# Alternating gate and query blocks, a later first turn, and constant transposes between two stages of an encoder kernel

### What does this kernel compute?

```python
D_MODEL, SEQ, CHUNK = 2048, 1024, 64
MLA_HEADS, MLA_NOPE, MLA_ROPE, MLA_V = 16, 128, 64, 128
Q_RANK = KV_RANK = 512

def mla_layer(x, norm_g, w_in, q_norm_g, w_uq, kv_norm_g, w_ukv,
              qn_g, qr_g, kn_g, kr_g, w_o, cos, sin):
    B, S, _ = x.shape
    h = rmsnorm(x, norm_g)
    proj = h @ w_in
    c_q, c_kv, k_r, gate = jnp.split(
        proj, [Q_RANK, Q_RANK + KV_RANK, Q_RANK + KV_RANK + MLA_ROPE], axis=-1)
    q = (rmsnorm(c_q, q_norm_g) @ w_uq).reshape(B, S, MLA_HEADS, MLA_NOPE + MLA_ROPE)
    kv = (rmsnorm(c_kv, kv_norm_g) @ w_ukv).reshape(B, S, MLA_HEADS, MLA_NOPE + MLA_V)
    q_n = rmsnorm(q[..., :MLA_NOPE], qn_g)
    q_r = rope(rmsnorm(q[..., MLA_NOPE:], qr_g), cos, sin)
    k_n = rmsnorm(kv[..., :MLA_NOPE], kn_g)
    v = kv[..., MLA_NOPE:]
    k_r = rope(rmsnorm(k_r[:, :, None, :], kr_g), cos, sin)
    q_cat = jnp.concatenate([q_n, q_r], axis=-1)
    k_cat = jnp.concatenate([k_n, jnp.broadcast_to(k_r, (B, S, MLA_HEADS, MLA_ROPE))], axis=-1)
    o = chunk_causal_attention(q_cat, k_cat, v, (MLA_NOPE + MLA_ROPE) ** -0.5)
    o = o.reshape(B, S, MLA_WIDTH) * jax.nn.silu(gate)
    return x + o @ w_o
```

### Which lines change?

Three things. The 40 wide blocks (latents and gate) and the 16 narrow ones (queries) are no longer taken slab by slab: from the end of gate 0 on they alternate by the string in the diff, and each pair is turned behind the third block after the one that follows its own last (`end_of[s] + 3`), where it was turned in the gate slab behind its group of three. In `KeyLatents` the turns of the first three latent tiles stand later among the projections. And 24 transposes of the constant identity stand ahead of the last latents' turn, 50 ahead of the first query block; nobody reads what they write.

```diff
--- before.py
+++ after.py
@@ -327,7 +327,7 @@
                     elif k % (KD // FIRST) == KD // FIRST - 1:
                         last.then_inc(x_used, 1)
 
-                TURNS = {(2, 6): 0, (2, 13): 1, **{(t, 8): t - 1 for t in range(3, NT)}}
+                TURNS = {(2, 13): 0, (3, 4): 1, (3, 10): 2, **{(t, 8): t - 1 for t in range(4, NT)}}
                 for k in range(KD):
                     ws.wait_split(pe, k // PER_BLOCK)
                     for t in range(2):
@@ -339,6 +339,8 @@
                             turn_c(TURNS[t, k])
                         if t == NT - 1 and k == KD - 4:
                             turn_kr(0)
+                for _ in range(24):
+                    nc.tensor.transpose(banks[:, 3, BANK - P:], ident[:, :], ident[:, :])
                 turn_c(NT - 1)
                 turn_kr(1)
 
@@ -424,7 +426,10 @@
                         act.wait_ge(consts_loaded, 16 * CONSTS)
                         nc.scalar.activation(kr_mask[CHUNK:P, :], mask_raw[CHUNK:P, :], ACT.Copy)
                         round_c(0)
-                    round_c(t - 1)
+                    if t == 3:
+                        round_c(1)
+                    if t >= 3:
+                        round_c(t - 1)
                     if t == NT - 1:
                         round_kr(0)
                 take_c(NT - 1)
@@ -506,9 +511,10 @@
                         for q in range(FIRST):
                             rest_x(t + 1, q)
                     invert_x(t)
-                    if t == 2:
-                        rest_c(0)
-                    rest_c(t - 1)
+                    if t in (2, 3):
+                        rest_c(t - 2)
+                    if t >= 3:
+                        rest_c(t - 1)
                     if t == NT - 1:
                         rest_kr(0)
                 norm_c(NT - 1)
@@ -531,15 +537,17 @@
         self.io, self.keep = io, keep
         gate_slab = lambda i: ("gate", i, io["gate_blocks"], (i + 1) * (KD // PER_BLOCK), KD)
         self.slabs = [("c", 0, io["gate_blocks"], 0, KD), gate_slab(0)]
-        for i in range(self.PAIRS_A):
-            self.slabs.append(("q", i, io["uq_blocks"], i * (KR // PER_BLOCK), KR))
-            if i % self.TRIPLE == self.TRIPLE - 1 or i == self.PAIRS_A - 1:
-                self.slabs.append(gate_slab(i // self.TRIPLE + 1))
+        self.slabs += [gate_slab(i) for i in range(1, SUB)]
+        self.slabs += [("q", i, io["uq_blocks"], i * (KR // PER_BLOCK), KR) for i in range(self.PAIRS_A)]
+        of_slab = lambda s: [(s, k) for k in range(0, self.slabs[s][4], PER_BLOCK)]
+        wide = iter([sk for s in range(SUB + 1) for sk in of_slab(s)])
+        narrow = iter([sk for s in range(SUB + 1, len(self.slabs)) for sk in of_slab(s)])
         self.plan, blocks = [], []
-        for s, (kind, i, w, first, kt) in enumerate(self.slabs):
-            for k in range(0, kt, PER_BLOCK):
-                self.plan.append((s, kind, i, k, kt))
-                blocks.append(block(w, first + k // PER_BLOCK, PER_BLOCK))
+        for turn in "g" * 16 + "qq" + "ggqggqggqgg" + "qq" + "ggqggqggqgg" + "qq" + "gqgqgqgqgggg":
+            s, k = next(wide if turn == "g" else narrow)
+            kind, i, w, first, kt = self.slabs[s]
+            self.plan.append((s, kind, i, k, kt))
+            blocks.append(block(w, first + k // PER_BLOCK, PER_BLOCK))
         self.ws = WeightStream(nc, "query_w", keep["ring"], blocks, 6, early=2)
         self.x, self.x_squares = (keep["x_place"][:, n * KD * LIVE:(n + 1) * KD * LIVE].rearrange("p (k n) -> p k n", n=LIVE)
                                   for n in range(2))
@@ -614,8 +622,7 @@
                 at(end_of[s] + 1, "sum", i)
                 at(end_of[s] + 2, "norm", i)
                 at(end_of[s] + 2, "rotate", i)
-                gate_at = next(end_of[z - 1] for z in range(s, len(slabs)) if slabs[z][0] == "gate")
-                at(gate_at + ((3, 5, 7) if i + TRIPLE < PAIRS_A + 1 else (4, 6))[i % TRIPLE], "turn", i)
+                at(end_of[s] + 3, "turn", i)
             elif kind == "gate":
                 at(min(end_of[s], len(plan) - 1), "scale", i)
                 at(min(end_of[s] + 1, len(plan) - 1), "silu", i)
@@ -626,10 +633,6 @@
 
         def turn_bank(i):
             return SUB + i % 2 * 2
-
-        def last_below(i, end):
-
-            return max((m for m in range(end) if m % 2 == i % 2), default=-1)
 
         def sync(sp):
             for n in range(PARTS):
@@ -690,7 +693,7 @@
                 pe.wait_ge(q_rotated, i + 1)
                 pe.wait_ge(n_normed, i + 1)
 
-                pe.wait_ge(q_copied, 2 * last_below(i, min((i // TRIPLE + 1) * TRIPLE, PAIRS_A)) + 2)
+                pe.wait_ge(q_copied, 2 * i + 2)
                 if i >= 2:
                     pe.wait_ge(q_split, 2 * i - 2)
                 for rope, (a, b) in enumerate(kinds):
@@ -703,6 +706,8 @@
                                                    q_rows[:, i % TRIPLE, t, y * QW + a:y * QW + b], ident[:, :])
                     last.then_inc(q_turned, 1)
 
+            for _ in range(50):
+                nc.tensor.transpose(banks[:, 0, 0:P], ident[:, :], ident[:, :])
             for n, (s, kind, i, k, kt) in enumerate(plan):
                 ws.wait_split(pe, n)
                 out = bank(kind, i)
@@ -713,10 +718,7 @@
                         pe.wait_ge(c_split, SUB)
                         pe.wait_ge(rq_ready, 1)
                     if i >= 2:
-                        pe.wait_ge(q_copied, 2 * i - 2)
-                    turned = last_below(i, i // TRIPLE * TRIPLE)
-                    if turned >= 0:
-                        pe.wait_ge(q_split, 2 * turned + 2)
+                        pe.wait_ge(q_split, 2 * i - 2)
                 for kk in range(k, k + PER_BLOCK):
                     if kind == "q":
                         for t, rows in tiles:
@@ -948,7 +950,7 @@
                         rest_turn(m)
 
         self.q_split, self.gate_added, self.gate_made = q_split, gate_added, gate_made
-        self.gates, self.queries_end = sum(slab[0] == "gate" for slab in slabs), end_of[len(slabs) - 2]
+        self.gates, self.queries_end = SUB, end_of[len(slabs) - 1]
         return sync, gpsimd, tensor, scalar, vector
```

### What does the profiler show before the change?

How to read it: one execution, slowest core, us unless ns; L and a number is a source line. 1 busy time by engine, 2 the same in 40 slices (tenths; PEclk the granted TensorE clock), 3 DMA queues, 4 the chain that set the end, 5 groups by cost and what they waited for, 6 DMA issues and landing times. The chain is left out here.

```text
span 927.1 us, 14180 instructions; the slowest of 8 cores (916.3 to 927.1 us)
## 1 busy us (share of the span) xinstructions
PE 848.5 (92%) x5514; PEld 777.9 (84%) x5514; DVE 584.4 (63%) x873; ACT 526.0 (57%) x1099; POOL 162.0 (17%) x267
## 2 busy tenths in 40 slices
PE   4989968998989999999999999988999988889797
PEld 4979967997989899999999998968999766667675
DVE  4444339858687355554555554466788389999965
ACT  4575447565665555545555464444555566767753
POOL 0001004011212322323232232311121110000000
PEclk9989988999999999999999999999999999999999
DMA  8875236673652100000010000065777598888885
GB/s 216 252 242 182 92 113 216 185 221 114 211 175 70 46 24 24 24 24 24 23 47 24 24 24 23 1 226 136 235 244 237 165 286 265 253 256 285 259 249 196
DMA packets 41618, 137.06 MB, mean 148 GB/s; under 512 B 7888, under 2 KB 8336, under 8 KB 39760
## 3 DMA queue, kind: packets, MB, share of 16 engines
q1 hardware_dynamic: 32480, 103.12, 36.1%
q10 hardware_dynamic: 9072, 33.03, 11.3%
HBM read 135.09 MB, written 1.05 MB: 147 GB/s over the span
## 5 line engine op out<-in xcount | busy, mean ns | idle before, releaser
L137 DVE TENSOR_TENSOR second_w_lo<-second_w_raw,second_w_hi 128x1024 fp32r<-128x1024 f32 x136 | 165.8, 1242 | 43.6 <-ACT second_w_hi L130 43.3
L130 ACT ACTIVATE second_w_hi<-second_w_raw 128x1024 fp32r<-128x1024 f32 x136 | 136.9, 1050 | 38.8 <-DMA second_w_raw<-in_second_blocks 18.5
L149 PE MATMUL la_kv<-kv_w_hi,c_hi 128*128 128x256 f32 x512 | 147.5, 288 | 0.4 <-DVE la_v_lo L1320 0.4
L150 PE MATMUL la_kv<-kv_w_lo,c_hi 128*128 128x256 f32 x512 | 144.6, 282 | 0.0
L151 PE MATMUL la_kv<-kv_w_hi,c_lo 128*128 128x256 f32 x512 | 144.6, 282 | 0.0
L159 PE MATMUL q_banks<-q_x_both,q_query_w_hi 128*128 128x384 f32 x320 | 98.0, 374 | 15.0 <-DVE q_query_w_lo L137 8.7
L149 PEld LDWEIGHTS la_kv<-kv_w_hi,c_hi 128*128 128x128 f32 x512 | 97.4, 190 | 1.7 <-DVE la_v_lo L1320 0.6
L150 PEld LDWEIGHTS la_kv<-kv_w_lo,c_hi 128*128 128x128 f32 x512 | 97.7, 191 | 0.9
L151 PEld LDWEIGHTS la_kv<-kv_w_hi,c_lo 128*128 128x128 f32 x512 | 97.6, 191 | 0.0
L149 PE MATMUL kl_banks<-kl_latent_w_hi,kl_x_hi 128*128 128x288 f32 x256 | 78.6, 307 | 13.4 <-DVE kl_latent_w_lo L447 12.0
L160 PE MATMUL q_banks<-q_x_both,q_query_w_lo 128*128 128x192 f32 x320 | 81.8, 256 | 0.0
(11 more groups left out here) (277 smaller groups left out, 2099.5 us busy)
## 6 DMA issues: line engine op xcount, KB each, us to landing
second_w_raw<-in_second_blocks SPq DMA_DIRECT2D x73, 512.0 KB, 6.2
second_w_raw<-in_second_blocks ACTq DMA_DIRECT2D x63, 512.0 KB, 6.3
ring<-in_gate_blocks SPq DMA_DIRECT2D x40, 512.0 KB, 4.7
ring<-in_x_rows SPq DMA_DIRECT2D x8, 1024.0 KB, 5.5
kv_w_raw<-in_ukv_blocks SPq DMA_DIRECT2D x16, 512.0 KB, 3.6
x_place<-in_x_tiles SPq DMA_DIRECT2D x6, 1024.0 KB, 6.3
ring<-in_uq_blocks SPq DMA_DIRECT2D x16, 384.0 KB, 3.3
kl_raw<-in_latent_blocks SPq DMA_DIRECT2D x8, 576.0 KB, 13.5
```

Source lines behind the costliest of these rows:

```text
L130: self.nc.scalar.activation(hi, raw, ACT.Copy).then_inc(self.hi_made, 1)
L137: self.nc.vector.tensor_tensor(lo, raw, hi.bitcast(F32), ALU.subtract).then_inc(self.lo_made, 1)
L149: nc.tensor.matmul(to, a_hi, b_hi, start=clear, stop=False, skip_group_check=True)
L150: nc.tensor.matmul(to, a_hi, b_lo, start=False, stop=False, skip_group_check=True)
```

### How long did it take before?

| | |
|---|---|
| time, median of 3 | 928.53 us |
| profiled execution, its time | 928.85 us |
| span of that execution's slowest core (core 0) | 927.1 us |
| spans of the cores | 916.3 to 927.1 us |
| TensorE busy, share of the span | 848.5 us, 92% |
| VectorE busy | 584.4 us, 63% |
| ScalarE busy | 526.0 us, 57% |
| TensorE busy at 50 to 60 us, granted clock | 8.51 of 10 us, 0.66 |
| TensorE busy at 130 to 140 us, granted clock | 2.19 of 10 us, 0.62 |
| TensorE busy at 140 to 150 us, granted clock | 7.07 of 10 us, 0.70 |
| TensorE busy at 220 to 230 us, granted clock | 9.54 of 10 us, 0.83 |
| one gate block on TensorE at full clock | 2.28 us (8 pairs of matmuls, 0.285 us apart) |
| one query block on TensorE at full clock | 2.1 us (12 matmuls, 0.18 us apart) |
| a gate block's load, issue to landing | 512 KB, 4.6 us |
| a query block's load, issue to landing | 384 KB, 3.3 us |

### Did it help?

The edit cost 2.5% of the run time.

The changed kernel takes 952.62 us (median; 950.99 to 956.33), the kernel before 930.02 us over the same runs. The ratio is 1.025, 95% interval 1.0227 to 1.0273: slower by about 23 us. One of the four executions of the kernel before, of 999.87 us, was in a slower state of the chip and is left out of the ratio; the other three have a median of 928.53 us.

What follows compares the result with a forecast made beforehand. TensorE was taken to set the pace, busy nine tenths of the first 300 us. The sum was 928.5 + 18 (turns) - 10 (waits and half clock) - 3 (latents) - 1 (constant transposes) = 932.5 us; predicted 932 us, range 918 to 943.

Steps and rivals of the forecast that it cites:

- the largest term of the sum: Query stage: TensorE meets the unfinished chain up to the rotation at seven turns, 2 to 4 us each, about 18 us added.
- The waits for weights and banks, 8.1 us, go away: Query stage: TensorE's waits of 7.3 us for split weights and 0.8 us for banks should go once query pairs spread out.
- 2 us of half clock are saved: Query stage: about 2 us at the half clock should go with the waits, part of the 10 us gain.
- The later first turns are worth 3 us: Latents: the 4.4 us wait for the first normed latents goes; 1.5 us gained here, perhaps 5 us on other cores.
- the transposes between the stages 1 us: Constant transposes stand in waits whose ends they don't move, and save about 1 us of slow clock.
- The strongest way to the other side: Fetches land sooner, the chain fits into about 10 us, turns cost 1 us each; kernel ends near 920 us.

### Why was the prediction wrong?

The main cause: TensorE comes to the turn of a query pair (its transposes) before VectorE has normed and rotated the pair, because VectorE's program puts the pair's sum, norm and rotation behind the splits (the making of the rests) of two weight blocks that can be loaded only once the pair's last block and the one after it have been used. At four of the eight pairs TensorE arrives 8.4 to 8.9 us after the pair's last matmul, while the chain from copy to rotation takes 11.6 to 13.5 us. TensorE waits 21.7 us at seven turns, and the clock falls behind four of these waits. With only VectorE's order changed, so that the sum and the norm come two splits earlier, the chain of the same four pairs takes 8.4 to 8.5 us, the turns wait 1.7 us in all, and the kernel takes 928.67 us in place of 952.62 us, the time of the kernel before (ratio 0.9991, 0.9965 to 1.0017).

I forecast 932 us, 918 to 943, with this mechanism as the largest term of the sum; 952.62 us lies outside. The mechanism of that term was right; its size and the other terms of the sum were off.

- *The waits for weights and banks, 8.1 us, go away when query blocks are spread among gate blocks.* 6.9 us of them did: none is left between the first pair and the attention. The other 1.2 us lie ahead of the first pair, where the change leaves them as they were.
- *TensorE meets an unfinished chain at seven turns, 2 to 4 us each, 18 us in all.* Seven waits, 1.7 to 4.7 us, 21.7 us in all: 3.7 us too few. Three of the seven, of 4.3 to 4.7 us, lie above my bound, two, of 1.7 and 1.8 us, below it. I had one chain of 13.3 us less 8.9 us ahead of me, 4.4 us, and shaved that down for smaller loads. The 8.9 us hold at four pairs only. The fourth, sixth and seventh pair end right where the pair before them is turned, so they have that turn and its wait in their own time, 11.7 to 15.9 us; their chains, held up on VectorE by the same late turn and by splits, take 13.1 to 17.0 us. That the two differ by only 1.7 to 2.1 us was not foreseen, and it is luck that the total came this near to 18 us.
- *2 us of half clock are saved.* This is the term that failed most: it had the wrong sign. I counted the fall of the clock that would go and none that my own seven waits would bring, though the trace of the kernel before had a fall behind a wait of 1.84 us at 220 us. After the change four stretches of 5 us stand at 0.66 to 0.72. By the granted clock 6.8 us are lost between the first pair and the attention on the slowest core, where 1.7 us were lost before: 5 us more. With the waits filled by constant transposes the clock stays at full speed, that part of the kernel takes 7.1 us less (median core), and the whole kernel 5.3 us less (947.37 us). Between 2 us saved and 5 us lost lie 7 us.
- *The later first turns are worth 3 us, the transposes between the stages 1 us.* With these two parts alone the kernel takes 930.17 us, ratio 0.9994 (0.9974 to 1.0014): nothing. On the slowest core the first latents' wait of 4.4 us became one of 4.5 us ahead of the fourth tile, whose activations are rounded only behind a load of 1 MB. The tile starts 1.5 us earlier, as I had said of this core, but the clock is at 0.66 behind its wait and it holds two turns in place of one, so the fifth starts 0.6 us later than before. The transposes end at 145.8 us, 4 us later than the first block used to start; that costs nothing, since the stage has caught up by the first query pair (186.7 us against 186.3 us).

Together these are 1.2, 3.7, 7 and 4 us, 16 of the 20 us between my sum and the measured time. The part behind the query stage takes 0.6 us more on the median core and 4.7 us more on the slowest; what makes it longer there stays open. The loss between the first pair and the attention is accounted for: it is 19.3 us on the slowest core, where TensorE's waits rose from 7.4 to 22.7 us and the loss by the clock from 1.7 to 6.8 us (together 20.4 us, since a part of the slow clock lies in the waits).

The strongest way to the other side named in the prediction was a chain of about 10 us that costs 1 us at each turn, and 920 us in all. Such a kernel was made by moving VectorE's steps: its chains took 8.4 to 12.3 us, its turns waited 1.7 us in all, and it took 928.67 us. From the first pair to the attention it was 3 us shorter than before, but the whole kernel no faster than can be told. So the alternation, with its turns in time, wins 3 us there, and not 10: new waits of 3.0 us for banks that a turn still occupies, and of 0.7 us for the gate's banks, took part of the room.

### What carries over to other kernels?

When a consumer is moved closer to its producer, count the producer's chain in the order of the program of each engine on it, with every step that stands ahead of it there and what that step waits for; here two splits of weights that wait for loads made a chain of 8.4 us into one of 11.6 to 13.5 us at four pairs, and a late turn of the pair before made it 17.0 us at two others. Where such a forecast puts new waits on TensorE, it has to put a price on the clock behind them too: here 5 to 7 us on top of 21.7 us of waits. And a wait that is moved off one instruction may stand ahead of the next one: look at when the data of the next piece are there before booking the gain.

### What did the runs show of the hardware?

GpSimd's two small operations on 128x4 elements between the sum and the power take 0.48 us when VectorE is idle, and 1.31 us when a split runs beside them; the power behind takes 1.64 us both times. The kernel before (its first pair), and then the changed kernel, GpSimd's rows first and VectorE's next split below them:

```profile
199.30 0.48 POOL L672 TENSOR_SCALAR q_r_head<-q_r_head 128x4 f32<-128x4 f32 x2 [13.31 <-DVE q_r_head L886]
199.86 1.64 POOL L675 TENSOR_TENSOR q_r_head<-q_r_head,q_power 128x8 f32<-128x8 f32 x1
...
201.06 1.23 DVE L137 TENSOR_TENSOR q_query_w_lo<-ring,q_query_w_hi 128x1024 fp32r<-128x1024 f32 x1 [1.92 <-ACT q_query_w_hi L130]
```

```profile
199.41 1.31 POOL L675 TENSOR_SCALAR q_r_head<-q_r_head 128x4 f32<-128x4 f32 x2 [13.04 <-DVE q_r_head L888]
200.80 1.64 POOL L678 TENSOR_TENSOR q_r_head<-q_r_head,q_power 128x8 f32<-128x8 f32 x1
...
199.17 1.22 DVE L137 TENSOR_TENSOR q_query_w_lo<-ring,q_query_w_hi 128x1024 fp32r<-128x1024 f32 x1
```

In the changed kernel VectorE runs a split from 199.17 to 200.39 us; in the kernel before it is idle from 199.13 to 201.06 us. The kernel before has the longer form too, 1.37 us at its third pair, again beside a split. The Trainium skill, "GPSIMD Engine Reference", section 1 (Specifications), says that GpSimd shares its SBUF interfaces with VectorE and contends with VectorE's instructions that have two SBUF inputs; the split is one (raw and rounded weight), and these rows agree. It adds 0.8 us to the chain of a query pair, which TensorE waits for in the changed kernel.

Constant transposes of float32 alone carried the clock up. Ahead of the query stage of the changed kernel TensorE did nothing else for 8.35 us; the granted clock is 0.64 from 135 to 140 us, 0.68 in the next stretch and 1.00 in the one behind, and the matmuls that follow are 0.285 us apart per pair from the second pair on, where before they took 0.53 us per pair until 146 us. Before, then after:

```profile
140.00:145.00 5.00, 3.49 (x13) 3.52 (x14) 5.00 (x4) 4.76 (x11) 5.00 (x4) 0.50 0.98 309
145.00:150.00 5.00, 3.59 (x21) 3.01 (x19) 5.00 (x7) 4.98 (x7) 4.75 (x7) 0.90 0.62 211
```

```profile
140.00:145.00 5.00, 5.00 (x34) 5.00 (x33) 5.00 (x4) 4.60 (x11) 5.00 (x4) 0.68 0.88 284
145.00:150.00 5.00, 5.00 (x40) 5.00 (x38) 5.00 (x7) 4.98 (x8) 4.75 (x7) 1.00 0.45 137
```

```profile
137.65 8.35 PE L710 MATMUL q_banks<-ident 128*128 128x128 f32 x50 [2.34 <-PEq L2009]
145.75 0.42 PE L159 MATMUL q_banks<-q_x_both,q_query_w_hi 128*128 128x384 f32 x1
146.01 0.25 PE L160 MATMUL q_banks<-q_x_both,q_query_w_lo 128*128 128x192 f32 x1
```
